# Gathering an expert's tokens by an indirect transfer and transposes instead of a one-hot product

## The diff under test

The token rows `XH` are stored once to a tensor in HBM. In the first step of each expert two one-column products of `SLOT` with the token numbers give, for each slot, the number of its token; ScalarE copies them as integers, and GpSimd issues an indirect transfer of 128 rows of 4 KB into the first half of `XH`. In the expert's last step eight transposes of these rows fill banks 2 and 3. Only the first expert's tokens still come from the one-hot product. `SLOT` is made one expert earlier than before, `SLOTW` when it was; the tables `CHOSEN`, `WEIGHT` and `PLACE` get one column more.

```diff
+    put("numbers", np.arange(T).reshape(NT, P).T)
...
+        SLOT_ROW = sb("slot_row", 1, dt=mybir.dt.int32)
+        token_rows = nc.dram_tensor("token_rows", (T, D), F32, kind="Internal").ap()
...
+        SLOT_TOKENS = XH[:, 0, :]
...
-                def gather(ready):
-
-                    pe.wait_ge(sem("slots_made"), ready)
+                def gather_first():
+
+                    pe.wait_ge(sem("slots_made"), 1)
...
+                def turn_tokens(E):
+
+                    pe.wait_ge(sem("tokens_gathered"), E * 16 + 16)
+                    for half in range(2):
+                        for c in range(4):
+                            k = 4 * half + c
+                            m = nc.tensor.transpose(banks[2 + half][:, c * P:c * P + P], SLOT_TOKENS[:, k * P:k * P + P], ident)
+                        m.then_inc(full[2 + half], 1)
...
                     if start:
                         pe.wait_ge(drained[7], E * BANK_FILLS[7] + (base[7] + 1))
+                        pe.wait_ge(sem("slots_made"), E + 2)
                         for tb in range(NT):
-                            m = nc.tensor.transpose(banks[7][:, tb * P:tb * P + P], SLOTW[:, tb, :], ident)
+                            nc.tensor.transpose(banks[7][:, tb * P:tb * P + P], SLOTW[:, tb, :], ident)
+                        for tb in range(NT):
+                            m = nc.tensor.matmul(banks[7][:, T:T + 1], SLOT[:, tb, :], cst("numbers")[:, tb:tb + 1],
+                                                 start=tb == 0, stop=tb == NT - 1)
                         m.then_inc(full[7], 1)
...
-                        gather(E + 2)
+                        turn_tokens(E)
                         down(E, EIT - 1, stop=True)
...
                         act.wait_ge(full[7], E * BANK_FILLS[7] + (base[7] + 2))
+                        copy(SLOT_ROW[:, :], banks[7][:, T:T + 1]).then_inc(sem("rows_known"), 1)
                         copy(SLOTT, banks[7][:, 0:T]).then_inc(drained[7], 1)
...
-                slots(0)
+                slots(0, CHOSEN, SLOT)
+                slots(0, WEIGHT, SLOTW).then_inc(sem("slots_made"), 1)
...
                 tokens_low(0, base[2], base[3])
+                slots(1, CHOSEN, SLOT).then_inc(sem("slots_made"), 1)
...
-                        slots(e + 1)
+                        slots(e + 1, WEIGHT, SLOTW)
+                        slots(e + 2, CHOSEN, SLOT).then_inc(sem("slots_made"), 1)
...
+            wait_drained(pool, *[("tokens", j) for j in range(4)])
+            pool.dma_start(token_rows.rearrange("(t p) n -> p t n", p=P), XH[:, :, :]).then_inc(sem("token_rows_kept"), 16)
+            rounds = expert_rounds(pool)
+            pool.wait_ge(sem("token_rows_kept"), 16)
+            for half in range(2):
+                pool.wait_ge(full[2 + half], moe_plan["base"][2 + half])
+            with pool.Fori(0, rounds):
+                with pool.Fori(0, NE):
+                    pool.wait_ge(sem("rows_known"), 1)
+                    pool.sem_clear(sem("rows_known"))
+                    pool.indirect_dma_start(SLOT_TOKENS, None, token_rows, bass.IndirectOffsetOnAxis(SLOT_ROW[:, 0:1], 0)) \
+                        .then_inc(sem("tokens_gathered"), 16)
```

More of the change, by code:

```diff
@@ L76 @@
                          + [("upto", P), ("iota", P), ("cos", NT * 16), ("sin", NT * 16), ("eps", 1), ("ones", P),
-                            ("quarter", P)])
+                            ("quarter", P), ("numbers", NT)])
 COL_AT, COL_W = pack([("mem_norm", KD), ("norm_mix", 2 * KD), ("norm_xattn", 2 * KD), ("norm_ffn", 2 * KD),
@@ L317, in build_program @@
         r.at = 17408 - 3 * 2048
-        CHOSEN = r.tile(NT, NE + 1)
-        WEIGHT = r.tile(NT, NE + 1)
-        PLACE = r.tile(NT, NE + 1)
+        CHOSEN = r.tile(NT, NE + 2)
+        WEIGHT = r.tile(NT, NE + 2)
+        PLACE = r.tile(NT, NE + 2)
         SLOT = r.tile(NT, P)
@@ L1169, in experts @@
                     for n, (lhs, tb) in enumerate(terms):
-                        m = nc.tensor.matmul(ps[:, at * 16:at * 16 + NE + 1], lhs, CHOSEN[:, tb, :],
+                        m = nc.tensor.matmul(ps[:, at * 16:at * 16 + NE + 2], lhs, CHOSEN[:, tb, :],
                                              start=n == 0, stop=n == len(terms) - 1)
@@ L1184, in gather @@
                         m.then_inc(full[2 + half], 1)
+                def turn_tokens(E):
[5 more added lines that the diff above has]
+                        m.then_inc(full[2 + half], 1)
                 claim("gather0", 2)
                 claim("gather1", 3)
-                gather(1)
+                gather_first()
                 base = list(fills)
@@ L2534, in column, with slots @@
                     return table[:, tb, bass.ds(e, 1)]
[L2536 to L2542, removed]
+                def slots(e, table, dst):
+                    for tb in range(NT):
+                        m = V_.tensor_scalar(dst[:, tb, :], cst("iota"), column(PLACE, tb, e), column(table, tb, e),
+                                             ALU.is_equal, ALU.mult)
+                    return m
                 def tokens_low(turn, filled2, filled3):
@@ L2600, in experts @@
                 for tb in range(NT):
-                    m = V_.tensor_scalar(PLACE[:, tb, :], ps[:, 16 * tb:16 * tb + NE + 1], 1.0, None, ALU.subtract)
+                    m = V_.tensor_scalar(PLACE[:, tb, :], ps[:, 16 * tb:16 * tb + NE + 2], 1.0, None, ALU.subtract)
                 step(m)
-                V_.tensor_scalar(PLACE[:, :, NE:NE + 1], PLACE[:, :, NE:NE + 1], float(P), None, ALU.subtract) \
+                V_.tensor_scalar(PLACE[:, :, NE:NE + 2], PLACE[:, :, NE:NE + 2], float(P), None, ALU.subtract) \
                     .then_inc(sem("places_moved"), 1)
-                slots(0)
+                slots(0, CHOSEN, SLOT)
+                slots(0, WEIGHT, SLOTW).then_inc(sem("slots_made"), 1)
                 dve.wait_ge(sem("places_moved"), 1)
@@ L2644, in experts @@
                         low(E + 1, "high_k", 0, 0)
-                    dve.wait_ge(sem("slots_made"), r_ * NE + (NE + 1))
+                    dve.wait_ge(sem("slots_made"), r_ * NE + (NE + 2))
                     V_.tensor_scalar(PLACE[:, :, :], PLACE[:, :, :], float(P), None, ALU.subtract) \
@@ L3057, in _ @@
                         step(V_.tensor_tensor(CHOSEN[:, tb, 0:NE], CHOSEN[:, tb, 0:NE], second, ALU.add))
-                    step(V_.tensor_copy(WEIGHT[:, :, NE:NE + 1], WEIGHT[:, :, 0:1]))
-                    V_.tensor_copy(CHOSEN[:, :, NE:NE + 1], CHOSEN[:, :, 0:1]).then_inc(sem("experts_chosen"), 1)
+                    step(V_.tensor_copy(WEIGHT[:, :, NE:NE + 2], WEIGHT[:, :, 0:2]))
+                    V_.tensor_copy(CHOSEN[:, :, NE:NE + 2], CHOSEN[:, :, 0:2]).then_inc(sem("experts_chosen"), 1)
                     experts()
```

## What the kernel has to compute

```python
def moe_swiglu(h, router, w1, w3, w2):
    b, s_len, d = h.shape
    ht = h.reshape(-1, d)
    logits = (ht @ router).astype(jnp.float32)
    top_val, top_idx = lax.top_k(logits, TOP_K)
    gates = jax.nn.softmax(top_val, axis=-1)
    combine = jnp.sum(jax.nn.one_hot(top_idx, N_EXPERTS, dtype=jnp.float32) * gates[..., None], axis=1)
    out = jnp.zeros_like(ht)
    for e in range(N_EXPERTS):
        out = out + combine[:, e:e + 1].astype(ht.dtype) * swiglu(ht, w1[e], w3[e], w2[e])
    return out.reshape(b, s_len, d)
```

## The kernel as it stood

| what | value |
|---|---|
| time, median of three runs | 2539.84 us (2537.97 to 2541.82) |
| profiled execution, its own time | 2540.64 us |
| span of its profile | 2538.7 us |
| mean granted TensorE clock | 0.994 |
| busy: TensorE matmul / weight load | 97% / 82% of the span |
| busy: VectorE / ScalarE / GpSimd | 72% / 57% / 1% |
| HBM read / written | 624.99 MB / 1.05 MB |

### One profiled run, no edit

How to read it: one execution, slowest core, us unless ns; L and a number is a source line. 1 busy time by engine, 2 the same in 40 slices (tenths; PEclk the granted TensorE clock), 3 DMA queues, 4 the chain that set the end, 5 groups by cost and what they waited for, 6 DMA issues and landing times.

```text
span 2538.7 us, 41988 instructions
## 1 busy us (share of the span) xinstructions
PE 2459.4 (97%) x14962; PEld 2092.2 (82%) x14962; DVE 1835.5 (72%) x2667; ACT 1458.7 (57%) x2114; POOL 28.7 (1%) x41
## 2 busy tenths in 40 slices
PE   7999999998999999999999989999999999999997
PEld 7798998997889988769988758888888888888886
DVE  4654876465547767746557749898989898989897
ACT  5544544423545445444344537787878787777775
POOL 0200000000000000000000000000000000000000
PEclk9999999999999999999999999999999999999999
DMA  7554654322656456236545249898989898989897
GB/s 303 195 204 160 239 197 187 117 100 102 232 184 266 172 201 224 95 120 246 198 166 193 76 174 361 334 368 326 366 331 378 323 372 328 376 321 380 320 379 274
DMA packets 87871, 627.41 MB, mean 247 GB/s; under 512 B 9793, under 2 KB 9953, under 8 KB 13025
## 3 DMA queue, kind: packets, MB, share of 16 engines
q1 hardware_dynamic: 84512, 613.45, 64.0%
q0 software_dynamic: 2704, 11.25, 1.2%
q10 hardware_dynamic: 560, 1.38, 0.1%
HBM read 624.99 MB, written 1.05 MB: 247 GB/s over the span
## 4 chain that ended last, share of the span: by engine, by line
PE 89%; DVE 5%; ACT 3%; issue 1%; DMA 1%; DVEq 0%; SPq 0%; ACTq 0%
PE bank L1212 24%; PE bank L1104 14%; PE bank L1240 12%; PE bank L1118 7%; PE bank L773 6%; PE bank L1039 6%; PE bank L677 4%; PE bank L688 3%; PE bank L728 2%; PE bank L1323 2%; PE bank L1182 1%; PE bank L1255 1%; PE bank L1227 1%; PE bank L630 1%; PE bank L886 1%
## 5 line engine op out<-in xcount | busy, mean ns | idle before, releaser
L1655 ACT ACTIVATE sb_parts<-sb_ring 128x1024 fp32r<-128x1024 f32 x922 | 922.9, 1054 | 98.8 <-PE bank L1240 42.0
L2558 DVE TENSOR_TENSOR sb_parts<-sb_ring,sb_parts 128x1024 fp32r<-128x1024 f32 x675 | 786.4, 1217 | 9.2 <-ACT sb_parts L1655 9.2
L1212 PE MATMUL bank<-sb_parts 128*128 128x512 f32 x2688 | 661.5, 396 | 1.8 <-DVE sb_parts L2550 1.7
L1212 PEld LDWEIGHTS bank<-sb_parts 128*128 128x128 f32 x2688 | 495.1, 188 | 112.5 <-issue 8.7
L1104 PEld LDWEIGHTS bank<-sb_parts 128*128 128x128 f32 x3168 | 384.1, 192 | 7.1 <-DVE sb_parts L2461 2.5
L1104 PE MATMUL bank<-sb_parts 128*128 128x256 f32 x3168 | 386.4, 283 | 2.8 <-DVE sb_parts L2461 1.6
L1240 PE MATMUL bank<-sb_parts 128*128 128x512 f32 x1344 | 323.9, 390 | 0.0
L1240 PEld LDWEIGHTS bank<-sb_parts 128*128 128x128 f32 x1344 | 251.7, 188 | 52.1
L2461 DVE TENSOR_TENSOR sb_parts<-sb_ring,sb_parts 128x1024 fp32r<-128x1024 f32 x198 | 232.6, 1219 | 36.6 <-ACT sb_parts L1655 36.6
L1118 PE MATMUL bank<-sb_parts 128*128 128x512 f32 x792 | 185.3, 390 | 0.0
L1655 ACT ACTIVATE sb_REG<-bank 128x512 f32<-128x512 f32 (+3 forms) x121 | 68.8, 575 | 191.9 <-PE bank L773 60.7
(11 more groups left out here) (408 smaller groups left out, 3116.2 us busy)
## 6 DMA issues: line engine op xcount, KB each, us to landing
sb_ring<-in_moe_panels SPq DMA_DIRECT2D x342, 1024.0 KB, 4.9
sb_ring<-in_ada_w SPq DMA_DIRECT2D x48, 1024.0 KB, 4.9
sb_ring<-in_ffn_w_up SPq DMA_DIRECT2D x44, 1024.0 KB, 6.8
sb_ring<-in_ffn_w SPq DMA_DIRECT2D x33, 1024.0 KB, 6.4
sb_ring<-in_w_in SPq DMA_DIRECT2D x26, 1024.0 KB, 5.0
sb_ring<-in_ffn_w_down SPq DMA_DIRECT2D x22, 1024.0 KB, 7.4
sb_ring<-in_xattn_wkv SPq DMA_DIRECT2D x16, 1024.0 KB, 5.2
sb_ring<-in_od_w_in SPq DMA_DIRECT2D x12, 1024.0 KB, 5.0
```

The source lines that it names most:

```text
L1212: m = nc.tensor.matmul(banks[par][:, :], x[:, k, :], w[:, cols], start=k == 0 and t == 0, stop=k == KD - 1 and t == 2, skip_group_check=True)
L1655: return nc.scalar.activation(out, in_, ACT.Copy)
L2558: V_.tensor_tensor(LOW[u], ring[slot][:, 1024 * c:1024 * c + 1024], HIGH[u], ALU.subtract) \
```

## A guess before measuring

The prediction took ScalarE's and VectorE's chain of weight and token parts to bound each expert's border. A gain of 0 to 2 us against one-column products (2.4 to 3.6 us) and a mask (under 1 us) gave some +3 us: 2543 us, range 2535 to 2552.

## Measured

About level: a run takes 0.21% more time than it did.

The changed kernel takes 2545.73 us (median of 20 runs, 2542.63 to 2551.75) against 2540.26 us (20 runs), ratio 1.0021 with a 95% interval of 1.0014 to 1.0028: 5.5 us more, between 3.6 and 7.1. The profiled execution has a span of 2543.5 us against 2538.7.

A forecast was written before the change was run, and what follows sets the result against it.

The forecast's parts named there:

- the 21.5 us saved on TensorE: Expert borders: 2.69 us less TensorE work per expert, eight experts; counting whole, some 2522 us; chance of faster 0.13.
- Almost none of the saving reaches the time: Expert border: ScalarE's and VectorE's chain covers the one-hot product, so the gain is 0 to 2 us in all.
- The 0 to 0.24 us per expert: Gain at each border, from VectorE's end at 1766.33 to the next expert's first product at 1766.57.
- this other chain: Behind the turned hidden block: ScalarE's three high parts, VectorE's three low parts (3.50 us), tokens' low part (1.28 us).
- TensorE then waits: Border: the down product can start at 1762.80 instead of 1763.57, then TensorE waits for 1766.33 as before.
- The one-column products: Each expert's first step: two products, four records, 0.45 us at most added on TensorE, 2.4 to 3.6 us for eight.
- The extra mask before the loop: Before the expert loop: VectorE makes one mask more, under 1 us.
- The transfer could delay panels, 11 us: Expert loop: each 0.52 MB gather delays panels 1.4 us if no lead absorbs it; about 2554 us; chance of slower 0.31.
- the clock, put at nothing: Expert borders: the prediction's sum has no term for a falling clock behind TensorE's waits.

## Review

### Why the prediction was right, and where its sum was not

The main cause of the outcome: the removed one-hot product was not what an expert's border waited for, and the idle time that its removal left on TensorE cost clock. (A border is taken from the first record of the one-hot product, or of the transposes in its place, in an expert's last step to the next scatter.) ScalarE's high parts and VectorE's low parts of the weights, and then the low part of the tokens, set when TensorE goes on; by the time that they reach the tokens, the product has filled its banks. With the transposes in place of the product, and none of the additions (no store, no row numbers, no transfer), the kernel took 1.0013 times as long as before (1.0004 to 1.0022), where the 21.5 us saved on TensorE would have made it 0.9915. Its mean granted clock was 0.991, as in the changed kernel, against 0.994 before.

- *Almost none of the saving reaches the time.* Right, and by the mechanism given. The next expert's first product starts 6.50 us behind the first transpose at the borders with full clock, and 6.50 us behind the first record of the one-hot product before. The 0 to 0.24 us per expert that the prediction allowed came out as nothing: those 0.24 us, from the end of VectorE's last part to TensorE's start, are there after the change too (1895.01 to 1895.25 us at one border). Before, TensorE's own down product ended at 1766.56 us and this other chain let the next expert's first product start at 1766.57, so that the border was a tie. The cross test left the last down panel of each expert almost unsplit, so that ScalarE and VectorE had less to do at the border: with the one-hot product the border then took 9.05 to 9.08 us and the kernel 2538.48 us, with the transposes 7.25 to 7.29 us and 2528.30 us, against 2541.59 us for the kernel before.
- *TensorE then waits.* Right: 1.80 us before the down product and 0.60 us before the next expert's first. The step that failed is to take this idle time as free. At four of seven borders of the profile the granted clock fell to about half behind it (0.54 over 3.20 us of one of them), and the border took 10.05 us instead of 9.35: 2.8 us. With the transposes made three times, which fills the wait with useless work, all seven borders took 9.33 to 9.36 us, every timed run had a mean clock of 0.994 or 0.995, and the kernel took 1.0008 times the time before (0.9999 to 1.0017). The profile of the kernel before had a sign of this: ahead of the experts, where TensorE worked 1.25 of 3.00 us between waits of 1.70 and 1.82 us, the granted clock was 0.50 in the 6 us that followed.
- *The one-column products, which give each slot its token's number, cost 2.4 to 3.6 us.* Mis-sized: 0.34 us on the chain each, but 0.12 us per expert in the time, 1.0 us for eight, since the rest fills a wait for VectorE a little later. With them, the stretch from an expert's first step to the next border took 107.47 to 107.51 us; with the row numbers taken from a constant it took 107.35 to 107.38 us, as before. The extra mask before the loop, put at under 1 us, costs VectorE 0.59 us about when TensorE starts the first expert's first product, and VectorE still waits 0.33 us for ScalarE before its next low part (0.84 us without the mask), so that it is covered.
- *The transfer could delay panels, 11 us.* It did not. Its rows land 7.2 to 7.4 us after the issue, almost 100 us ahead of the transposes, and doubling the transfer left each expert's stretch at 107.5 us. The Trainium skill, "DMA: Bandwidth & Descriptors", section "Anatomy of one DMA — SWDGE (gpsimd) path", gives 2.0 us plus the bytes at 436 GB/s for a transfer issued by GpSimd, which makes an estimate of 3.2 us for 0.52 MB. The trace's 7.3 us for this indirect transfer, beside the panels, are more than twice that.

So the forecast of 2543 us was near the measured 2545.73 us with another make-up, and that is in part luck: the products, put at 2.4 to 3.6 us, gave 1.0 us, and the clock, put at nothing, gave 2.8 us, between the first and the last scatter of the profile, which differ by 3.63 us in all. The ratio of 1.0021 lies just beyond the 0.2% to which the prediction gave its largest chance, 0.56, and among the slower outcomes, to which it gave 0.31.

The timed runs' mean clock is that of the profiled run, 0.991, so that on average the clock probably fell about as often in them as in the profile. The profile's 3.63 us lie at the lower end of the interval of the measured difference, 3.6 to 7.1 us. Where the rest of the 5.5 us comes from, if it is real, stays open. The first scatter started anywhere from 1515.8 to 1523.0 us in the eight profiles, but that spread arises ahead of what was edited: the product of the tokens with the router's weights, before the store of the token rows is issued, starts at 1494.1 to 1500.8 us in them already, so that single spans say little at this size. From that product to the first scatter it is 21.9 to 22.2 us in the five profiles with the store, and 21.7 to 22.1 us in the three without, so that the store shows no cost, though it was not taken out alone.

### What to carry to other kernels

Before shortening an engine's work at a border, follow the other engines from the last common event: if their chain ends as late as the work, the gain is idle time, however busy the first engine looks. Here TensorE was busy 60.00 of 60.00 us in the loop, and 2.69 us less work per expert gained nothing. Shorten that chain first, or both together. And where a trace shows that an engine's clock falls behind idle time, price the idle time that a removal makes: here it cost 0.70 us at each border between experts at which the clock fell, and nothing was saved.

### What was not expected of the hardware

- A wait of 1.80 us, after 0.9 us of transposes, was followed by half clock at four of seven borders, and by full clock at the other three with the same records and waits. The same pattern gave, in one profile each, one slow border of seven with the transposes alone and none of the additions, five with the transfer made twice, four with the row numbers taken from a constant. What decides it at one border was not tried.
- The half clock made the down product 4.62 us long instead of 3.06, but the border only 0.70 us longer. The 0.60 us of waiting for VectorE behind it were gone, so that the next expert's first product started 0.79 us late (7.29 instead of 6.50 us behind the first transpose), with the clock back at full.
- With the eight transposes made three times, TensorE did 16 more transposes per expert, 1.74 us by their records (2.78 instead of 1.04), and the stretch between the first and the last scatter was 2.7 us shorter than with eight.
